# Down products of two feed-forwards: interleaved eight-block form against a second phase of seven block products

## The diff under test

The down products leave the pair loop. In the first phase each pair is followed by the next pair at once; the hidden activations of two tiles ("mid") are written to a buffer, four block combinations are made of them (hidden_sums, VectorE), and seven blocks a mid are stored in DRAM. In the second phase the mids are taken in groups of two (the last group of the first feed-forward of three). For each of seven block products the blocks of the group are loaded, split by ScalarE and VectorE, and multiplied by the weight operand (seven per mid, with four sums on GpSimd), 4 outputs x 3 matmuls for each mid. VectorE adds four banks per block product to x; x is put into a combined form during pairs 2 and 3 (differences) and taken back at the end of the last group. In the first phase the gate row and the convolution now lie in PSUM banks 5 to 7, and the first tap of the convolution goes to ScalarE. The splits and the squares of x for the following norm, which stood inside the last group, come during and after its last block product (ends), GpSimd adding up the squares.

```diff
--- before.py
+++ after.py
+DORD = (E_A22, E_A11, E_S1, E_A12, E_S3, E_S2, E_S4)
+SUMS = (E_S1, E_S3, E_S2, E_S4)
+HIDDEN = ("T4", "T1", "T3", "T2", "B11", "B21", "B22")
...
-        for q in range(self.n_pairs):
-            for i in range(7):
-                if i == PRE and self.begins(q):
-                    self.kinds += [("down", q // pairs - 1, c) for c in range(4)]
-                self.kinds.append(("pair", q, i))
...
+        self.kinds = [("pair", q, i) for q in range(n_pairs) for i in range(7)]
         self.kinds += [("emb", 0, 0), ("emb", 0, 1)]
-        self.kinds += [("down", groups - 1, c) for c in range(4)]
+        self.kinds += [("down", m, i) for ms in self.groups for i in DORD for m in ms]
         self.kinds += [("emb", 1, 0), ("emb", 1, 1)]
...
-FF1 = Plan(0, G1, 2, 0, 0, 0, 0, (1, 3, 0, 2), (2, 3, 0, 1), 19)
-FF2 = Plan(1, G2, 1, FF1.entries, FF1.full, FF1.n_pairs, G1, (0, 2, 1, 3), (0, 1, 2, 3), 13)
+FF1 = Plan(0, FT, (2, 2, 2, 2, 3), None, (1, 3, 0, 2), (1, 3, 2, 0), 18)
+FF2 = Plan(1, FT2 // 2, (2,) * 8, FF1, (0, 2, 1, 3), (0, 1, 2, 3), 13)
...
+        gate_row, conv, upper = banks(5), banks(5), ps[:, 7, :]
...
+            def store_hidden(ff, m):
+                sp_.wait_ge(hid_comb, ff.mid0 + m + 1)
+                dst = hidden[ff.turn][m]
+                sp_.dma_start(dst[:, 0:4, :], hcomb[:, :, :]).then_inc(hid_out, 16)
+                sp_.dma_start(dst[:, 4, :], hbuf[:, 0, 0:HALF]).then_inc(hid_out, 16)
+                sp_.dma_start(dst[:, 5:7, :].rearrange("p a b -> p (a b)"), hbuf[:, 1, :]).then_inc(hid_out, 16)
+            def load_block(ff, of, n):
+                g, at_ = divmod(n, 7)
...
+                ms = ff.groups[g]
+                sp_.wait_ge(hid_out, 48 * (ff.mid0 + ms[-1] + 1))
+                if n >= 2:
+                    sp_.wait_ge(block_lo, ff.block0 + n - 1)
+                elif n:
+                    sp_.wait_ge(f_full, ff.done(ff.n_pairs - 1, E_S4))
+                src = hidden[ff.turn][ms[0]:ms[-1] + 1, :, HIDDEN.index(B_OF[DORD[at_]]), :]
+                sp_.dma_start(of.wait_[n % 2][:, 0:len(ms), :], src.rearrange("m p t -> p m t")
+                              ).then_inc(block_in[n % 2], 16)
...
+                def combine(m, i):
+                    jj = ff.depth_of[m]
+                    total, (q0, q1, q2, q3) = of.sums[jj][:, :], of.raw[jj]
...
+                for ms in ff.groups:
+                    for lows_of, sums_of in ((E_A22, E_S1), (E_A11, E_S3), (E_S1, E_S2), (E_A12, None),
+                                             (E_S3, None), (E_S2, E_S4), (E_S4, None)):
+                        for m in ms:
+                            down_low(m, lows_of)
+                        if sums_of is not None:
+                            for m in ms:
+                                combine(m, sums_of)
...
-            def downward(ff, of, g):
-                for c in range(4):
-                    r = ff.place(ff.down_entry(g, c))
-                    pe.wait_ge(e_lo, ff.down_entry(g, c) + 1)
-                    for t in range(2):
-                        for hf in range(2):
-                            n = 2 * KT * (ff.group0 + g) + 4 * c + 2 * t + hf
-                            bank = 5 + n % 3
-                            if n >= 3:
-                                pe.wait_ge(x_add, n - 2)
-                            cols = slice(hf * HALF, (hf + 1) * HALF)
-                            for k in range(NB):
-                                if c == 0 and t == 0 and hf == 0:
-                                    pe.wait_ge(hid_lo, NB * (ff.group0 + g) + k + 1)
-                                w = slice((NB * t + k) * P, (NB * t + k + 1) * P)
-                                wh, wl = ring(w_hi, r)[:, w], ring(w_lo, r)[:, w]
-                                hi, lo = of.hidden[0][k][:, cols], of.hidden[1][k][:, cols]
-                                mm(ps[:, bank, :], wh, hi, start=(k == 0), stop=False)
-                                mm(ps[:, bank, :], wh, lo, start=False, stop=False)
-                                last = mm(ps[:, bank, :], wl, hi, start=False, stop=(k == NB - 1))
+            def downward(ff, of, g, at_):
+                i = DORD[at_]
+                n = 7 * g + at_
+                ms = ff.groups[g]
+                pe.wait_ge(block_lo, ff.block0 + n + 1)
+                if n == 0:
+                    pe.wait_ge(hid_ready, 22 + 2 * ff.n_pairs if ff.turn else ff.n_pairs)
+                elif n == 1:
+                    pe.wait_ge(e_out, 2 * KT * ff.turn + KT)
+                    pe.wait_ge(f_read, 7 * (ff.pair0 + ff.n_pairs))
+                for jj, m in enumerate(ms):
+                    e = ff.down_entry(m, i)
+                    r = ff.place(e)
+                    pe.wait_ge(e_lo, e + 1)
+                    hi, lo = (of.ring[n % 3][t][:, jj, :] for t in range(2))
+                    for c in range(4):
+                        if jj == 0 and n >= 2:
+                            pe.wait_ge(x_add, ff.added(g, at_, c) - 8)
+                        out = ps[:, ff.bank(g, at_, c), :]
+                        w = slice(c * P, (c + 1) * P)
+                        wh, wl = ring(w_hi, r)[:, w], ring(w_lo, r)[:, w]
+                        ends = jj == len(ms) - 1
+                        mm(out, wh, hi, start=(jj == 0 and at_ in (0, 1, 4, 5)), stop=False, skip_group_check=True)
+                        mm(out, wh, lo, start=False, stop=False, skip_group_check=True)
+                        last = mm(out, wl, hi, start=False, stop=(ends and at_ not in (0, 1, 4)),
+                                  skip_group_check=True)
+                        if ends or c == 3:
                             last.then_inc(f_full, 1)
...
-                        if i == PRE and ff.begins(q):
-                            downward(ff, of, q // ff.pairs - 1)
                         product(ff, of, q, i)
                         if q == 1 and i == 0:
                             pe.wait_ge(acc_free, half_no(u_last, 1))
                             row_bcast(n_stat, 2)
                 embed(ff, 0)
-                downward(ff, of, ff.groups - 1)
+                for g in range(len(ff.groups)):
+                    for at_ in range(7):
+                        downward(ff, of, g, at_)
                 embed(ff, 1)
...
+            def add_down(ff, g, at_):
+                i = DORD[at_]
+                for c in range(4):
+                    n = ff.added(g, at_, c)
+                    row, hf = {E_S1: (c + KPAIR, 1), E_A12: (c, 0), E_S4: (c, 1)}.get(i, (c + KPAIR, 0))
+                    dst = x[:, row, hf * HALF:(hf + 1) * HALF]
+                    dve.wait_ge(f_full, ff.bank_done(g, at_, c))
+                    if n - 4 > ff.add0:
+                        dve.wait_ge(x_add, n - 4)
+                    ends = i == E_S4 and g + 1 == len(ff.groups)
+                    if ends:
+                        tt(dst, dst, ps[:, ff.bank(g, at_, c), :], ALU.subtract).then_inc(x_add, 1)
+                    else:
+                        tt(dst, ps[:, ff.bank(g, at_, c), :], dst, ALU.add).then_inc(x_add, 1)
+            def block_low(ff, of, n):
+                g = n // 7
+                if g < len(ff.groups):
+                    d = len(ff.groups[g])
+                    hi, lo = of.ring[n % 3]
+                    dve.wait_ge(block_hi, ff.block0 + n + 1)
+                    tt(lo[:, 0:d, :], of.wait_[n % 2][:, 0:d, :], hi[:, 0:d, :].bitcast(F32),
+                       ALU.subtract).then_inc(block_lo, 1)
...
+            def differences(j):
+                r = slice(2 * j, 2 * j + 2)
+                step(tt(x12[:, r, :], x22[:, r, :], x12[:, r, :], ALU.subtract))
+                step(tt(x22[:, r, :], x21[:, r, :], x22[:, r, :], ALU.subtract))
...
+                for g in range(len(ff.groups)):
+                    for at_ in range(7):
+                        if g + 1 == len(ff.groups) and at_ == 6:
+                            for j in range(2):
+                                r = slice(2 * j, 2 * j + 2)
+                                dve.wait_ge(x_add, ff.added(g, 5, 3))
+                                tt(x22[:, r, :], x21[:, r, :], x22[:, r, :], ALU.subtract).then_inc(x_fin, 1)
+                            dve.wait_ge(x_fin, 2 * ff.turn + 2)
+                            for j in range(2):
+                                r = slice(2 * j, 2 * j + 2)
+                                step(tt(x12[:, r, :], x22[:, r, :], x12[:, r, :], ALU.subtract))
+                            low(4)
+                            low(5)
+                        add_down(ff, g, at_)
+                        block_low(ff, of, 7 * g + at_ + 3)
+                low(6)
+                low(7)
+                for k in range(KPAIR):
                     low(k)
-            def lower_row(ff, q, first, second, between=(lambda n: None)):
+            def hidden_sums(m):
```

(249 more changed lines are left out.)

469 lines of the change are left out of this document (222 added, 247 removed).

## The computation

```python
def conv_glu(h, w_gate, w_up, conv_w, conv_b, w_down):    # D_FF = 2816, first block
    a = h @ w_gate
    u = h @ w_up
    ap = jnp.pad(a, ((0, 0), (1, 1), (0, 0)))
    c = conv_b
    for j in range(3):
        c = c + ap[:, j:j + S] * conv_w[j]
    return (jax.nn.gelu(c, approximate=False) * u) @ w_down
# first block:  x = x + conv_glu(rmsnorm(x, norm_ffn_g), ...)
#               x = x + (p @ w_ple) * sigmoid(rmsnorm(x, norm_ple_g) @ w_ple_gate)
# second block, D_FF_2 = 4096:
f = jnp.square(jax.nn.relu(rms_norm(h, norm2_g) @ w_ff1))
h = h + f @ w_ff2
h = h + sigmoid(rms_norm(h, norm3_g) @ w_ple_gate) * (p @ w_ple_proj)
```

## Where the time went without the edit

| | before |
|---|---|
| time, median of 3 | 2798.19 us |
| profiled execution, span | 2796.3 us |
| TensorE matmuls busy | 2729.9 us (98%), 14,818 matmuls |
| VectorE busy | 1903.1 us (68%) |
| ScalarE busy | 1008.8 us (36%) |
| GpSimd busy | 1185.4 us (42%) |
| granted TensorE clock | 0.9 or more in all 40 slices |
| down matmuls of the first feed-forward | 1,056 (352 on each of L1212, L1213, L1214) |
| down matmuls of the second feed-forward | 1,536 (512 on each of the same lines) |

### Its profile

One profiled execution on the slowest core, in us unless ns is written; L12 is line 12 of the kernel. 1 busy time (PEld: TensorE's weight loads), 2 busy tenths in 40 slices (PEclk: granted clock), 3 DMA queues, 4 the chain that ended last, 5 costly groups with the idle time before them and its releaser, 6 DMA issues. The chain is left out here.

```text
span 2796.3 us, 37299 instructions
## 1 busy us (share of the span) xinstructions
PE 2729.9 (98%) x14818; PEld 2203.1 (79%) x14818; DVE 1903.1 (68%) x2244; ACT 1008.8 (36%) x1482; POOL 1185.4 (42%) x705
## 2 busy tenths in 40 slices
PE   8999999999899999999999999999999999999999
PEld 6888877777678888888888666678778888888887
DVE  7777577777877777667768778846855555554555
ACT  5555533332422222222353455522332232232251
POOL 3111100012467766667665311132465555555553
PEclk9999999999999999999999999999999999999999
DMA  3111011121111111111212111112111111111112
GB/s 123 34 42 43 30 47 39 39 72 62 42 49 57 55 55 49 50 53 57 68 55 89 47 39 39 39 45 106 42 56 47 56 53 49 53 49 56 54 61 75
DMA packets 66119, 152.18 MB, mean 54 GB/s; under 512 B 8120, under 2 KB 12064, under 8 KB 65952
## 3 DMA queue, kind: packets, MB, share of 16 engines
q1 hardware_dynamic: 61632, 135.78, 15.6%
q10 hardware_dynamic: 4320, 14.09, 1.3%
HBM read 138.92 MB, written 8.56 MB: 53 GB/s over the span
## 5 line engine op out<-in xcount | busy, mean ns | idle before, releaser
L1039 PE MATMUL ps<-a_hi,w_hi 128*128 128x512 f32 x1120 | 463.4, 414 | 12.0 <-POOL w_lo L893 10.4
L888 POOL TENSOR_TENSOR w_hi<-w_raw,der 128x1024 fp32r<-128x1024 f32 (+1 forms) x55 | 99.9, 1817 | 846.1 <-PE ps L1041 765.1
L1041 PE MATMUL ps<-a_hi,w_lo 128*128 128x512 f32 x1120 | 439.8, 393 | 0.0
L1040 PE MATMUL ps<-a_lo,w_hi 128*128 128x512 f32 x1120 | 438.5, 392 | 0.0
L946 POOL TENSOR_TENSOR w_lo<-w_raw,w_hi 128x512 fp32r<-128x512 f32 x214 | 323.8, 1516 | 270.0 <-ACT w_hi L2560 269.9
L2228 DVE TENSOR_TENSOR x<-ps,x 128x512 f32<-128x512 f32 x432 | 295.4, 689 | 149.5 <-PE ps L1214 146.3
L2560 ACT ACTIVATE w_hi<-w_raw 128x512 fp32r<-128x512 f32 (+1 forms) x251 | 170.3, 680 | 540.7 <-PE ps L1214 238.7
L1039 PEld LDWEIGHTS ps<-a_hi,w_hi 128*128 128x128 f32 x1120 | 211.9, 189 | 57.6 <-issue 17.0
L1041 PEld LDWEIGHTS ps<-a_hi,w_lo 128*128 128x128 f32 x1120 | 210.9, 188 | 46.5
L946 POOL TENSOR_TENSOR w_lo<-asum,w_hi 128x512 fp32r<-128x512 f32 x114 | 165.1, 1448 | 185.1 <-ACT w_hi L2560 185.1
L1040 PEld LDWEIGHTS ps<-a_lo,w_hi 128*128 128x128 f32 x1120 | 211.9, 189 | 35.5 <-issue 0.2
(11 more groups left out here) (405 smaller groups left out, 6244.7 us busy)
## 6 DMA issues: line engine op xcount, KB each, us to landing
w_raw<-in_w_mix SPq DMA_DIRECT2D x54, 512.0 KB, 3.6
w_raw<-in_w_f SPq DMA_DIRECT2D x96, 256.0 KB, 2.6
w_raw<-in_w_gu SPq DMA_DIRECT2D x88, 256.0 KB, 2.6
w_raw<-in_w_ple SPq DMA_DIRECT2D x16, 512.0 KB, 3.5
chunk<-in_w_f SPq DMA_DIRECT2D x32, 256.0 KB, 3.0
chunk<-in_w_dn SPq DMA_DIRECT2D x22, 256.0 KB, 3.0
w_raw<-in_w_dn SPq DMA_DIRECT2D x22, 256.0 KB, 3.0
x<-in_x SPq DMA_DIRECT2D x8, 512.0 KB, 7.6
```

Source lines behind the costliest of these rows:

```text
L1039: mm(ps[:, bank, :], wh, hi[:, k, cols], start=(k == 0), stop=False)
L1040: mm(ps[:, bank, :], wh, lo[:, k, cols], start=False, stop=False)
L1041: last = mm(ps[:, bank, :], wl, hi[:, k, cols], start=False, stop=(k == nk - 1))
```

## Measured

Change in run time: -1.2%.

The changed kernel takes 2763.14 us (2761.77 to 2764.32, 4 runs) against 2797.27 us of the kernel before in the same measurement: a ratio of 0.9876, 95% interval 0.9862 to 0.9890. It is faster by 34.1 us, where 324 matmuls fewer at one start every 0.2267 us are 73.5 us. So 39.4 us of that gain are missing.

What follows compares the result with a forecast made beforehand. TensorE was taken to bound both feed-forwards; 324 fewer matmuls (73.5 us) give 2724.7 us, and some 10 us coming back from low-part waits and the two ends make about 2735 us, range 2725 to 2762 us.

Steps and rivals of the forecast that it cites:

- 3 to 4 us an end: At each feed-forward's end: 3 to 4 us lost, as squares of x are added up after the last block product.
- Faster, because TensorE bounds the feed-forwards and loses 324 matmuls: Both feed-forwards: one down-product matmul in eight goes, all on the path, at 0.2267 us each; chance of faster 0.94.
- forecast gross gain of 73.5 us: Down products: 324 fewer matmuls at 0.2267 us each, giving 2724.7 us before any losses come back.
- GpSimd keeps up: Pairs and mids: 11 operations take 17.3 or 15.8 us against TensorE's 19.04; 2 to 3 us spare in first feed-forward.
- The case that the forecast feared most: Feed-forwards: VectorE and GpSimd slow each other, a unit takes 22.0 us, kernel about 2917 us; chance of slower 0.05.
- Its term of 3 us for waits for low parts: Feed-forward phases: TensorE occasionally waits for low parts made by GpSimd, 3 us put on it.
- VectorE keeps up: Second phase: 28 bank adds per two mids at 0.69 us, 19 of 38 us, besides seven splits; pair load falls.
- The DRAM round trip is hidden: Second phase: blocks are asked for from DRAM several products ahead; no time was put on it.

## Review

### Why the prediction was right in direction and wrong in size

The forecast was 2735 us, from 2725 to 2762, and the kernel took 2763.1. The main cause is the two ends of the feed-forwards. TensorE stood still for 15.2 and 15.5 us there, because the low part of the first gate weights stood behind six sums of squares in GpSimd's order, where the forecast had put 3 to 4 us an end. With that low part alone moved ahead of the third sum the kernel took 2752.9 us.

- **Faster, because TensorE bounds the feed-forwards and loses 324 matmuls: right.** The down products went from 2,592 matmuls to 2,268. With 324 put back in the second phase the kernel took 68.3 us more. With both ends cleared, in a kernel that leaves out most of the adding of squares, it took 2728.1 us, 69.5 us less than before, close to the forecast gross gain of 73.5 us. The starts are one every 0.2267 us in both second phases, as before.
- **GpSimd keeps up: right, with more to spare than forecast.** The forecast put its eleven operations (seven low parts, four sums) at 17.3 us for a unit of 84 matmuls, which takes TensorE 19.04 us, in the first feed-forward. While pairs ran there it was busy 303 of 400 us (14.4 us a pair), and in the second phases 16.0 and 16.1 us a unit. Of the sums that the forecast compared, one took 2.00 us before and 1.29 us now while pairs ran, where the gate row and the convolution lie in PSUM; in the second phase some sums take 2.1 to 2.3 us. One of 2.28 us, started at 2601.06 us, overlapped with a VectorE split of two SBUF inputs (2600.16 to 2602.18). The page "SBUF — State Buffer" of the Trainium skill, in its section on two separate sides, says that a VectorE operation with two SBUF inputs and a GpSimd operation that reads SBUF exclude each other for a whole instruction. The two durations of one shape, 1.29 and 2.28 us, agree with it, though no run here took such an operation away alone. The case that the forecast feared most, 2.0 us for all eleven operations and a slower kernel, did not come about. Its term of 3 us for waits for low parts in the phases was too large: the pair products waited 1.3 us for them, against 1.0 before.
- **VectorE keeps up: right.** Its add of a bank to x took 0.688 us, as before, and it was busy 155 of 209.5 us in the second phase of the first feed-forward.
- **The DRAM round trip is hidden: right.** TensorE has no wait for a block in the second phases, while the DMA share rose from 0.17 to 0.48.
- **3 to 4 us at each end: this term failed, and it is the miss.** The forecast looked at when the sum of squares would be needed, and not at what else stands in the helpers' orders. The low part of the first gate weights comes behind six of the eight sums, 2.4 us each and more. Those used to run under the last down group and the start of the embedding product. Now four of the eight row tiles of x are final only when the last block product ends, and ScalarE makes seven of the eight squares only after it has rounded those four. So GpSimd stood idle 8.95 us while the embedding product ran, then made five sums and the low part, and TensorE stood still 15.2 and 15.5 us. With only that low part moved ahead of the third sum the stops fell to 5.4 and 5.6 us and the kernel took 2752.9 us. With the sums cut to 32 columns they were 7.9 and 8.2 us and the kernel took 2748.7 us. With the short sums and also the first weight unit and the embedding outputs early on ScalarE, the stops were 0.7 us and the kernel took 2728.1 us. That shows the ends as the main cause; no run made the squares early with the sums at full width.
- **The clock behind a stop was not in the sum.** After 15 us without a matmul the granted clock was 0.57 for 4.4 us, near the lower of its two levels (1.2 GHz), with 11 starts instead of 19. That is about 2 us an end (an estimate: 4.4 less 11 x 0.2267 is 1.9). The page "TensorE: Matmul & The Clock Gate" of the Trainium skill, Part 1, says that the engine falls to half rate when idle and comes back under load; the 0.63 us matmuls behind the stop against 0.39 us elsewhere agree.
- **The account.** The stops are 30.6 us and the slow clock about 4 us. Two new waits in the last pair of each feed-forward, where VectorE splits the first block before it reads that pair's bank, are 4.4 us. Waits for embedding outputs are 1.2 us longer (2.3 against 1.1). That is about 40 us, against 39.4 missing. The waits in the pairs were not tried by themselves. They stayed at 2.22 us each when the ends were cleared, and that kernel was still 4.0 us short of the 73.5.

### What to carry to other kernels

When work on the bounding engine is moved or removed, list what ran under it on the others, and read the order of each helper engine from there on: a short operation that the next stage needs first may stand behind a long row of others that had been free. Read also what feeds that row: here GpSimd idled 8.95 us under the embedding product because ScalarE came to its second square late. The cheap remedy is the order; the low part moved ahead of four sums gave back 10 us with one number changed. The stops became 19.6 us shorter, but 7.7 us came back as waits for the eight sums, which are the next limit.

### What the runs showed of the hardware

TensorE's first matmuls after a stop of only 5.4 us were also slow: 0.77 us and then 0.63 us for a 128x512 matmul, against 0.39 us, with a granted clock of 0.60 and 12 starts in 4.3 us. So several short stops may cost as much clock as one long stop; no run compared the two. And the add of a PSUM bank to x on VectorE took 0.688 us in the second phase, as the 0.689 us before, although the DMA engines moved 150 GB/s instead of 55 and GpSimd was busy 84% of the time.
